# A two-layer expert-retrieval step: VectorE's rows, slots and gate chunks in another order

## The edit

The u rows of the prompt tile are no longer spread over the first five steps of the query loop: six more stand ahead of the residuals, and the rest ahead of the loop. 66 v rows instead of 52 stand in the loop's later nine steps, and so 6 instead of 20 beside the search of tile 3. Four more search steps of tile 2 leave the dense v stage. Twelve v rows move ahead of the slots of tile 1. The slots of tiles 3, 4 and 1 go from blocks 43, 75 and 101 to 40, 72 and 99, with their first chunks 3, 3 and 2 blocks earlier; the chunks of tile 4 take 24 blocks instead of 23, those of tile 1 18 instead of 16.

```diff
+BEFORE_OUT = 14
-QUERY_ROWS = 52
+QUERY_ROWS = [0] * 7 + [10, 10, 11, 6, 6, 6, 6, 6, 5]
+PV_QUERY = sum(QUERY_ROWS)
+BEFORE_SLOTS = 12
-SEARCHED_EARLY = 16
+SEARCHED_EARLY = 20
-SLOT_BLOCKS = {43: 3, 75: 4, 101: 1}
+SLOT_BLOCKS = {40: 3, 72: 4, 99: 1}
 def chunk_block(k, q):
     if k == 3:
-        return 47 + q if q < SEARCH_CHUNKS else 70 + (q - SEARCH_CHUNKS) // 2
-    first, blocks = {4: (77, 23), 1: (103, 16)}[k]
+        return 44 + q if q < SEARCH_CHUNKS else 67 + (q - SEARCH_CHUNKS) // 2
+    first, blocks = {4: (74, 24), 1: (101, 18)}[k]
     return first + blocks * q // CHUNKS
...
-                        if b == 41:
+                        if b == 38:
                             top_softmax(3)
-                        if b == 65:
+                        if b == 62:
                             top_softmax(4)
-                        if b == 100:
+                        if b == 97:
                             gelu_dots(1)
...
-                    if b == 17 - SEARCHED_EARLY + FIRST_V + 2:
+                    if b == FIRST_V:
                         top_softmax(2)
...
                     if latent:
-                        prompt_rows(GP)
+                        prompt_rows(BEFORE_OUT)
...
                     if latent:
-                        prompt_rows(SLOTS - IN_ROWS - 40 - GP - OUT_ROWS * (nt - 1) - 20)
+                        prompt_rows(SLOTS - IN_ROWS - 40 - BEFORE_OUT - OUT_ROWS * (nt - 1))
                     modulation("summed")
                     for j in range(2 * PH):
-                        if latent and j < 5:
-                            prompt_rows(4)
                         if latent and j == 7:
                             expert_weights(0)
                         if latent and j >= 7:
-                            add_rows(0, QUERY_ROWS * (j - 7) // 9, QUERY_ROWS * (j - 6) // 9)
+                            add_rows(0, sum(QUERY_ROWS[:j]), sum(QUERY_ROWS[:j + 1]))
                         first_tile_keys(g, j)
...
                     if i < 12:
-                        add_rows(0, QUERY_ROWS + (PV_EARLY - QUERY_ROWS) * i // 12,
-                                 QUERY_ROWS + (PV_EARLY - QUERY_ROWS) * (i + 1) // 12)
+                        add_rows(0, PV_QUERY + (PV_EARLY - PV_QUERY) * i // 12,
+                                 PV_QUERY + (PV_EARLY - PV_QUERY) * (i + 1) // 12)
...
+                beside = PV_EARLY + BEFORE_SLOTS
+                add_rows(0, PV_EARLY, beside)
                 slots_out(1)
                 for i in range(CHUNKS):
                     one_hots(1, i)
-                    add_rows(0, PV_EARLY + (PV_LATE - PV_EARLY) * i // CHUNKS,
-                             PV_EARLY + (PV_LATE - PV_EARLY) * (i + 1) // CHUNKS)
+                    add_rows(0, beside + (PV_LATE - beside) * i // CHUNKS, beside + (PV_LATE - beside) * (i + 1) // CHUNKS)
+                for i in range(2 * PH, SEARCHED_EARLY):
+                    choosing(2, i)
```

## What the kernel has to compute

```python
def peer(h, w_q, key1, key2, u_tab, v_tab):
    ...
    t1, i1 = lax.top_k(s1, PEER_TOPK)
    t2, i2 = lax.top_k(s2, PEER_TOPK)
    ...
    top, pos = lax.top_k(cand, PEER_TOPK)
    idx = jnp.take_along_axis(cand_idx, pos, axis=-1)
    g = jax.nn.softmax(top, axis=-1)
    ...
    def experts(args):
        xb, ib, gb = args
        a = jnp.einsum('thkd,td->thk', u_tab[ib], xb)
        w = (jax.nn.gelu(a.astype(jnp.float32)) * gb).astype(xb.dtype)
        return jnp.einsum('thk,thkd->td', w, v_tab[ib])
```

## Where the time went without the edit

| what | value |
| --- | --- |
| time, median of 3 | 3630.78 us |
| profiled execution: its time / its span | 3625.82 us / 3624.0 us |
| TensorE matmul busy | 3382.0 us (93%) |
| VectorE busy | 2617.4 us (72%) |
| GpSimd busy | 1680.8 us (46%) |
| stretch 608 to 766 us: TensorE busy, share of the DMA engines | 152.18 us of 158, 0.98 |
| stretch 908 to 1056 us: TensorE busy, granted clock, DMA share | 127.54 us of 148, 0.93, 1.05 |
| stretch 1162 to 1838 us (dense v): TensorE busy, granted clock | 674.58 us of 676, 1.00 |
| one v row on VectorE (line 1368), mean | 1281 to 1283 ns |
| VectorE idle ahead of the first residual of the latent tiles (at 420 us) | 7.84 us |

### Profiler output for the unedited kernel

The page is one execution under the profiler, slowest core; times in us unless marked ns, Lnnn a source line. Parts: engine busy times, 40 slices in busy tenths (PEclk is TensorE's granted clock), DMA queues, the critical chain, the costliest instruction groups (busy, mean ns, idle before and its releaser), DMA issues.

```text
span 3624.0 us, 38732 instructions
## 1 busy us (share of the span) xinstructions
PE 3382.0 (93%) x12726; PEld 2092.0 (58%) x12726; DVE 2617.4 (72%) x6009; ACT 857.5 (24%) x2206; POOL 1680.8 (46%) x1361
## 2 busy tenths in 40 slices
PE   6897889999989999999988969999997999999998
PEld 2454456889878444444435544578896864444443
DVE  0378787898876866666644798689989767666666
ACT  1214311147742000000021060111676310000000
POOL 2035465444642555566400553654456225556661
PEclk9897899999999999999988989999999999999999
DMA  9967588999999999999965866899999999999994
GB/s 343 346 215 278 197 318 317 378 361 367 407 400 382 392 414 414 400 413 412 375 251 182 319 228 206 315 392 377 365 384 408 399 371 401 414 413 401 410 415 168
DMA packets 413480, 1263.52 MB, mean 349 GB/s; under 512 B 35217, under 2 KB 139153, under 8 KB 370273
## 3 DMA queue, kind: packets, MB, share of 16 engines
q0 software_dynamic: 192000, 721.61, 51.1%
q1 hardware_dynamic: 171296, 514.20, 37.1%
q10 hardware_dynamic: 49984, 25.23, 2.3%
HBM read 1174.07 MB, written 86.84 MB: 348 GB/s over the span
## 4 chain that ended last, share of the span: by engine, by line
PE 63%; DVE 15%; DMA 11%; POOL 5%; issue 3%; ACT 2%; SPq 0%; DVEq 0%; ACTq 0%; POOLq 0%
PE P L1006 22%; PE P L979 12%; PE V L1006 5%; PE O L1006 5%; POOL ring L690 5%; DVE late L1368 4%; PE P L776 4%; DMA w_ring<-in_peer_uT_dram 4%; PE P L953 3%; PE P L759 2%; DMA ring<-in_w_mod_dram 2%; DVE ring L1350 2%; DMA gate_d<-area 2%; PE T L991 2%; DMA ring<-in_peer_v_dram,eidx 2%
## 5 line engine op out<-in xcount | busy, mean ns | idle before, releaser
L690 POOL DMA_INDIRECT ring<-in_peer_u_dram,eidx x768 | 983.5, 1281 | 1002.7 <-DVE ring L1350 638.0
L1350 DVE SCALAR_TENSOR_TENSOR ring<-ring,h 128x1024 f32<-128x1024 f32 x768 | 918.3, 1222 | 165.8 <-DMA ring<-in_peer_u_dram,eidx 160.9
L690 POOL DMA_INDIRECT ring<-in_peer_v_dram,eidx x512 | 657.9, 1285 | 643.1 <-DVE late L1368 391.3
L979 PE MATMUL P<-hT,w_ring 128*128 128x256 f32 x4096 | 921.0, 383 | 20.4 <-DMA w_ring<-in_peer_uT_dram 20.4
L1006 PE MATMUL P<-w_ring,area 128*128 128x512 f32 x2048 | 920.1, 593 | 1.7 <-DVE area L1551 1.5
L979 PEld LDWEIGHTS P<-hT,w_ring 128*128 128x128 f32 x4096 | 778.7, 193 | 122.5 <-issue 21.3
L1006 PEld LDWEIGHTS P<-w_ring,area 128*128 128x128 f32 x2048 | 389.3, 190 | 491.7 <-issue 491.6
L1368 DVE SCALAR_TENSOR_TENSOR late<-ring,dots,late 128x1024 f32<-128x1024 f32 x254 | 325.8, 1283 | 45.3 <-DMA ring<-in_peer_v_dram,eidx 30.7
L1368 DVE SCALAR_TENSOR_TENSOR h<-ring,dots,h 128x1024 f32<-128x1024 f32 x254 | 325.5, 1281 | 22.8 <-DMA ring<-in_peer_v_dram,eidx 7.3
L1006 PE MATMUL V<-w_ring,qT 128*128 128x512 f32 x512 | 261.6, 592 | 0.0
L1006 PE MATMUL O<-w_ring,qT 128*128 128x512 f32 x512 | 261.5, 592 | 0.0
(11 more groups left out here) (246 smaller groups left out, 3367.6 us busy)
## 6 DMA issues: line engine op xcount, KB each, us to landing
w_ring<-in_peer_uT_dram SPq DMA_DIRECT2D x128, 1024.0 KB, 8.8
w_ring<-in_peer_vB_dram SPq DMA_DIRECT2D x128, 1024.0 KB, 8.2
ring<-in_w_mod_dram POOLq DMA_DIRECT2D x48, 1024.0 KB, 8.2
w_ring<-in_peer_wq_dram SPq DMA_DIRECT2D x64, 512.0 KB, 6.5
h<-acts_d SPq DMA_DIRECT2D x64, 512.0 KB, 10.1
w_ring<-in_w_in_dram SPq DMA_DIRECT2D x48, 512.0 KB, 4.8
area<-gate_d SPq DMA_DIRECT2D x16, 1536.0 KB, 14.6
hT<-gate_d SPq DMA_DIRECT2D x16, 1536.0 KB, 14.7
```

Source lines behind the costliest of these rows:

```text
L690: pool.indirect_dma_start(out=ring[:, b, :], out_offset=None, in_=tables["uv".index(phase)], in_offset=bass.IndirectOffsetOnAxis(ap=eidx[: ...
L979: mm = pe.matmul(out[:, 0:TOKENS], w[:, c * P:(c + 1) * P], hT[:, c, TOKENS:2 * TOKENS], start=c == 0, stop=c == DC - 1)
L1350: dve.scalar_tensor_tensor(ring[:, b, :], ring[:, b, :], 1.0, h2[:, k, :], ALU.mult, ALU.mult, accum_out=dots[:, k, row:row + 1]).then_inc ...
```

## Measured

New time over old: 1.0062, so slower.

The changed kernel takes 3647.18 us (median of 7 runs, 3638.74 to 3667.26) against 3628.03 us before (median of 7). The ratio is 1.0062, 95% interval 1.0043 to 1.0082: slower by 0.6%, where faster was forecast. The profiled execution took 3638.74 us, its span is 3636.9 us. Each trace shows one execution, here the fastest of seven, so a difference of a few us between two traces says little unless other kernels repeat it.

What follows compares the result with a forecast made beforehand. The prediction took TensorE to bound the stage, with VectorE the next limit. It summed 4 us left from the query-loop wait and 6 us of DMA waits on u blocks to 10 us, and predicted 3621 us, range 3600 to 3641.

Steps and rivals of the forecast that it cites:

- The wait in the query loop: TensorE's 7.32 us wait in layer 0's query loop nearly vanishes; u blocks begin about 7 us earlier in each layer.
- The slots of tile 3: VectorE's slots, asked for 10.4 us earlier, come 12 us earlier; TensorE's wait for them grows from 5.96 to about 11 us.
- the 7 us: Each layer's earlier start of the u blocks; after the longer slot wait some 2 us a layer remain, 4 us in all.
- The waits for u blocks: TensorE's DMA waits on u blocks, 20.4 us in all, shrink by a third, 6 us.
- The strongest way to the other side: Gathers hold VectorE back: slots only 4 us earlier, each layer loses 6 us there, about 3643 us; slower by over 0.3%: 0.18.

## Looking back

### Why the prediction was wrong

The main cause of the slowdown is that the change gives away more in two places than its new sequence wins. It moves twelve v rows into a stretch whose DMA engines are already full, where their gathers make TensorE's loads of u blocks late; and it places the slots three blocks ahead of the point at which VectorE has them, so that TensorE stands and waits. The new order of rows and searches alone, with old slots and no rows ahead of the slots of tile 1, took 3612.69 us, ratio 0.9939. Adding the twelve v rows ahead of those slots brought it to 3634.61 us (ratio 1.0016). Adding instead the earlier places of slots and chunks brought it to 3634.83 us (ratio 1.0014). So each costs some 22 us, and with both the kernel ends at 1.0062. The table adds, from one trace each, the time from the first u block to the first dense v block and TensorE's waits, both layers together:

| the new sequence, with | time, us | u blocks, us | waits for u blocks, us | waits for slots, us |
| --- | --- | --- | --- | --- |
| nothing else | 3612.69 | 1121.5 | 21.6 | 5.3 |
| twelve rows ahead | 3634.61 | 1144.8 | 32.6 | 4.5 |
| slots and chunks earlier | 3634.83 | 1146.5 | 12.4 | 25.7 |
| both: the change | 3647.18 | 1159.3 | 23.5 | 23.7 |

In the kernel before, the u blocks took 1129.8 us. The two losses overlap: 23.4 and 25.0 us longer with one of them, 37.9 us longer with both. A part of that shows behind the slots of tile 1, where the late u blocks cost 7 to 8 us in layer 0 with the old places and about 1 us with the new ones. Why they hurt less there was not tried.

- The wait in the query loop would nearly vanish, and the u blocks begin about 7 us earlier in each layer. For the wait this held: it fell from 7.32 to 1.53 us. The u blocks of layer 0 began 10.4 us earlier, and 4.5 to 7.2 us earlier in the three other traces with this order. In layer 1 they began 1.7 us earlier than in the kernel before, so the lead was not kept.
- The slots of tile 3 would come 12 us earlier, and the wait for them grow to about 11 us. This held for the wait, 12.1 and 11.6 us; the slots came 14.6 us earlier in layer 0 and 4.8 us in layer 1.
- Of the 7 us some 2 us a layer, 4 us in all, would be left. This was mis-sized: with the sequence and the new places, but without the twelve rows, the kernel is 0.14% (5 us) slower than before, though its trace still shows it 1.4 us ahead at the end of layer 0's u blocks. The larger miss is that nothing was won by moving the places. In layer 0 VectorE has its slots out 154.6 us after the first u block with the old places and the new, so every block by which the place moves ahead is lost; three blocks in two layers are 20.8 us, nearly all of the 22. Behind the wait of 12.9 us for the slots, 64 matmuls took 15.8 us at a granted clock of 0.88; behind a wait of 2.2 us they took 13.98 at 1.00. But behind one of 2.5 us with the old places they took 15.7 at 0.89, so this part does not belong to the places alone. The six prompt rows ahead of the residuals were not free either: they meet gathers that arrive too slowly (4.34 us for one of them), and TensorE's waits for the normalised tokens rose from 10.4 to 13.8 us.
- The waits for u blocks would shrink by a third, 6 us, "because fewer rows are gathered there and the chunks are spread wider". This is the step that failed, in its sign: the waits were 23.5 us instead of 20.4. Its first reason was false, as the change itself says: between the slots of tile 4 and of tile 1, where all of these waits stood before, twelve rows more were gathered, 77 instead of 65. They add 11 us of waits in the two layers with either places (from 21.6 to 32.6, and from 12.4 to 23.5), and on top of the new order and places they made the kernel 12 us slower, where 6 were to be won. The second reason may have been right: with slots and chunks earlier the waits fell by 9 us. Whether the wider spread did that or the longer stand at the slots was not separated, and it won no time, since the waits for slots rose by 20 us.

A row is 128 x 1024 numbers of 4 bytes, so twelve are 6.3 MB; the engines moved 408 GB/s in that stretch, with a share of 1.04. By an estimate from these numbers the rows take the engines for 15.4 us a layer; the cost measured was about 11 us a layer with the old places. The twelve rows were seen as VectorE's work only, and VectorE did have 16.3 us idle there, waiting for the gelu of tile 1's dots. That view was tested: twelve instructions of the same size that gather nothing, put in the same place in the kernel before, left the time unchanged (ratio 1.0004, 0.9987 to 1.0021), while the twelve rows put there alone made it slower by 0.6% (ratio 1.0060). Nor did the rows make VectorE late for TensorE: in the kernel before with these rows TensorE waited 0.7 and 1.6 us for the slots of tile 1, against 6.2 us for one late u block.

How the gathers reach TensorE shows in the transfers issued in that stretch: the sizes, and the median time from issue to landing. Before:

```profile
w_ring<-in_peer_uT_dram SPq DMA_DIRECT2D x13, 1024.0 KB, 24.6
...
ring<-in_peer_v_dram,eidx POOLq DMA_INDIRECT x8, 10.8
```

and after:

```profile
w_ring<-in_peer_uT_dram SPq DMA_DIRECT2D x13, 1024.0 KB, 29.4
...
ring<-in_peer_v_dram,eidx POOLq DMA_INDIRECT x20, 13.1
```

A u block pair lands 29.4 us after its issue instead of 24.6, and TensorE is busy for 9.8 us with a pair (127.09 us for 13 pairs before). The other kernels repeat it: 28.7 and 29.5 us with the twelve rows in this stretch, 24.1 and 24.8 without them, and 25.2 with the work that gathers nothing. The Trainium skill, page "DMA: Bandwidth & Descriptors", section "Issuing engines are not separate DMA queues", states that transfers issued by the scalar, sync or gpsimd engine run on the same 16 engines and interleave. By that rule more gathers of GpSimd leave less of these engines to the block loads of SyncE, and this trace agrees: 29.4 us against 24.6.

The strongest way to the other side that was named, about 3643 us, came near the measured 3647.18 us by luck: it put all of the loss at the slots, with a wait of some 19 us by its own sum (5.96 + 7 + 10.4 - 4); the wait was 12.1 and 11.6 us, and the other loss, the gathers of the twelve rows, was not in it.

### What to carry to other kernels

A row that is moved carries its transfer with it: before filling an engine's idle time, read the DMA share of the stretch as well, for idle VectorE time beside full DMA engines was no room for gathers here. A consumer's place in a fixed order should stand where its producer is ready; ahead of that, each place gave back its own length as a wait. A change of several parts is best forecast and read by parts: here one part wins 0.6% and two others lose 0.8% each. The forecast set the whole only against the kernel before, and so did not ask what the new order would win with the old places.

### What the runs showed of the hardware that was not expected

Loads of 1 MB that land 8.2 to 8.8 us after their issue in the median of the whole run took 24.6 us, and with twelve gathers more 29.4 us, where gathers, block loads and gate stores share the engines at 406 to 408 GB/s. The cost of such lateness comes later, too: with the twelve rows in the kernel before, the stretch behind the slots of tile 1 took 126.6 us instead of 118.7, although it had 16 gathers instead of 28, and its granted clock was 0.97 instead of 1.00. A wait for a u block of 6.2 us stands in that stretch, and the 16 matmuls right behind it took 5.21 us, where 16 of the next block took 3.62.
